# X of levels 0 to 4: a VectorE transpose of 32 by 32 blocks in place of a TensorE transpose and a ScalarE copy

### What does this kernel compute?

```python
    a_kk = jnp.where(strict, jnp.einsum('bhncd,bhnsd->bhncs', k_beta, k) * decay, 0.0)
    eye = jnp.eye(C, dtype=f32)
    t_inv = lax.linalg.triangular_solve(eye + a_kk, jnp.broadcast_to(eye, a_kk.shape),
                                        left_side=True, lower=True, unit_diagonal=True)
    u = jnp.einsum('bhncs,bhnse->bhnce', t_inv, v_beta)
    w = jnp.einsum('bhncs,bhnsd->bhncd', t_inv, k_beta * jnp.exp(g)[..., None])
```

### What was edited?

After levels 0 to 4, VectorE makes X from T with its own transpose, which turns every 32 by 32 block in its place. It does so right behind its update of each batch. TensorE's transposes and ScalarE's copies of these levels go; level 5 keeps them.

```diff
--- before.py
+++ after.py
@@ -40,6 +40,7 @@
 
 UNITS = 5
 LEVELS = 7
+BLOCK_TURNS = 5
 
 ATT_PLACES = (0, 2, 3)
 QK_UNITS = HEADS + KV_HEADS * len(ATT_PLACES)
@@ -369,6 +370,10 @@
     def at_level(p, lvl, b):
 
         return 3 * (LEVELS - 1) * p + 3 * (lvl - 1) + b + 1
+
+    def at_turn(p, lvl, b):
+
+        return 3 * (LEVELS - 1 - BLOCK_TURNS) * p + 3 * (lvl - BLOCK_TURNS) + b + 1
 
     def at_update(p, lvl, b):
 
@@ -737,7 +742,7 @@
                 act.wait_ge(conv_stored[1], 16 * 3 * HEADS // 2)
             def copy_x(lvl, b):
 
-                act.wait_ge(x_turned, at_level(p, lvl + 1, b))
+                act.wait_ge(x_turned, at_turn(p, lvl, b))
                 act.activation(Xm[b][:, :, :], bank[X_BANK[b]][:, 0:batch_n[b] * P].rearrange("p (c n) -> p c n", n=P), ACT.Copy).then_inc(x_copied, 1)
 
             def copy_y(lvl, b):
@@ -745,23 +750,17 @@
                 act.wait_ge(y_mm, at_level(p, lvl, b))
                 act.activation(Ym[b][:, :, :], bank[Y_BANK[b]][:, 0:batch_n[b] * P].rearrange("p (c n) -> p c n", n=P), ACT.Copy).then_inc(ym_copied, 1)
 
-            copy_x(0, 0)
-            copy_x(0, 1)
             gates_to(p, HIGHS_AT["front"])
             for lvl in range(1, LEVELS):
                 copy_y(lvl, 0)
                 copy_y(lvl, 1)
-                if lvl == 1:
-                    copy_x(0, 2)
                 gates_to(p, HIGHS_AT[f"lvl{lvl}"])
                 copy_y(lvl, 2)
-                if lvl < LEVELS - 1:
-                    copy_x(lvl, 0)
-                    copy_x(lvl, 1)
                 if lvl == 4:
                     gate_values(2 * p)
-                if lvl < LEVELS - 1:
-                    copy_x(lvl, 2)
+                if BLOCK_TURNS <= lvl < LEVELS - 1:
+                    for b in range(3):
+                        copy_x(lvl, b)
 
             for s in range(3):
                 for j in range(2):
@@ -1116,6 +1115,21 @@
                 dve.wait_ge(t_upd, at_update(p, lvl - 1, b))
             dve.tensor_tensor(Tm[b][:, :, :], Tm[b][:, :, :], bank[Y_BANK[b]][:, 0:n * P].rearrange("p (u n) -> p u n", n=P), ALU.subtract).then_inc(t_upd, 1)
 
+        def turn_blocks(p, lvl, b):
+
+            n = batch_n[b]
+            if lvl == 0:
+                dve.wait_ge(t_made, 3 * p + b + 1)
+                if p:
+                    dve.wait_ge(oks_mm, p)
+                    dve.wait_ge(ovn_mm, p)
+                elif b == 0:
+                    for i in range(2):
+                        dve.wait_ge(conv_stored[i], 16 * 3 * HEADS // 2)
+            else:
+                dve.wait_ge(t_upd, at_update(p, lvl, b))
+            dve.transpose(Xm[b][:, :, :].rearrange("p u n -> p (u n)"), Tm[b][:, :, :].rearrange("p u n -> p (u n)")).then_inc(x_copied, 1)
+
         def update_x(p, b):
 
             n = batch_n[b]
@@ -1154,6 +1168,7 @@
             dve.tensor_tensor(Tm[b][:, :, :], amat[b][:, :, :], joins[:, 0, :].unsqueeze(1).to_broadcast([P, batch_n[b], P]), ALU.mult).then_inc(t_first, 1)
             dve.wait_ge(t_first, 3 * p + b + 1)
             dve.tensor_tensor(Tm[b][:, :, :], ident[:, :].unsqueeze(1).to_broadcast([P, batch_n[b], P]), Tm[b][:, :, :], ALU.subtract).then_inc(t_made, 1)
+            turn_blocks(p, 0, b)
 
         dve.wait_ge(dm_cast, 3)
         dve.wait_ge(le_in, 32)
@@ -1179,6 +1194,8 @@
                 for b in range(3):
                     if lvl < LEVELS - 1:
                         update_t(p, lvl, b)
+                        if lvl < BLOCK_TURNS:
+                            turn_blocks(p, lvl, b)
                     else:
                         update_x(p, b)
                 lows_to(p, f"lvl{lvl}")
@@ -1581,21 +1598,13 @@
             following = p < PAIRS - 1
             def turn_t(lvl, b):
 
-                if lvl == 0:
-                    pe.wait_ge(t_made, 3 * p + b + 1)
-                else:
-                    pe.wait_ge(t_upd, at_update(p, lvl, b))
+                pe.wait_ge(t_upd, at_update(p, lvl, b))
                 for i in range(batch_n[b]):
                     last = pe.transpose(part(bank[X_BANK[b]], i), Tm[b][:, i, :], ident[:, :])
                 last.then_inc(x_turned, 1)
 
 
-            pe.wait_ge(exponents, 4 * p + 3)
-            turn_t(0, 0)
             gate_rows(ROWS_FRONT // 4)
-            pe.wait_ge(exponents, 4 * p + 4)
-            turn_t(0, 1)
-
             pe.wait_ge(decays, 4 * p + 2)
 
             def level_y(lvl, b):
@@ -1622,17 +1631,18 @@
                 if lvl == 1:
                     pe.wait_ge(own_made, p + 1)
                 level_y(lvl, 1)
-                if lvl == 1:
-                    turn_t(0, 2)
                 gate_rows(1)
                 level_t(lvl, 0)
                 level_y(lvl, 2)
                 level_t(lvl, 1)
-                turn_t(lvl, 0)
+                if lvl >= BLOCK_TURNS:
+                    turn_t(lvl, 0)
                 level_t(lvl, 2)
-                turn_t(lvl, 1)
+                if lvl >= BLOCK_TURNS:
+                    turn_t(lvl, 1)
                 gate_rows(at_point[f"lvl{lvl}"] - 1)
-                turn_t(lvl, 2)
+                if lvl >= BLOCK_TURNS:
+                    turn_t(lvl, 2)
                 if (p, lvl) == (2, 3):
                     ada_sum(4)
             level_y(LEVELS - 1, 0)
```

### What does the profiler show before the change?

How to read it: one execution, slowest core, us unless ns; L and a number is a source line. 1 busy time by engine, 2 the same in 40 slices (tenths; PEclk the granted TensorE clock), 3 DMA queues, 4 the chain that set the end, 5 groups by cost and what they waited for, 6 DMA issues and landing times.

```text
span 1310.6 us, 16414 instructions; the slowest of 8 cores (1289.9 to 1310.6 us)
## 1 busy us (share of the span) xinstructions
PE 1120.3 (85%) x6486; PEld 972.4 (74%) x6486; DVE 982.7 (75%) x1151; ACT 712.2 (54%) x1037; POOL 179.1 (14%) x192
## 2 busy tenths in 40 slices
PE   0522999999999987998898888989996999999995
PEld 0322789999999976887786877868775777777774
DVE  3578658898777758766767767877977889888884
ACT  0301845554345456445455455547767677777773
POOL 0000000242011111421421420610000000000000
PEclk9955899999899986787799998999998999999998
DMA  9999495898678789264254253368998899999992
GB/s 284 339 327 341 158 298 191 248 276 279 204 238 268 233 261 307 79 219 139 97 212 149 100 219 129 143 222 250 345 347 297 276 344 347 333 346 343 333 348 105
DMA packets 47324, 326.80 MB, mean 249 GB/s; under 512 B 5632, under 2 KB 5632, under 8 KB 9744
## 3 DMA queue, kind: packets, MB, share of 16 engines
q1 hardware_dynamic: 42192, 306.59, 69.8%
q0 software_dynamic: 5056, 19.17, 4.7%
HBM read 320.50 MB, written 5.24 MB: 249 GB/s over the span
## 4 chain that ended last, share of the span: by engine, by line
PE 57%; DVE 21%; DMA 10%; ACT 7%; issue 5%; SPq 0%; POOL 0%; DVEq 0%; ACTq 0%; POOLq 0%
PE bank L1330 14%; PE bank L1332 13%; PE bank L1331 13%; DVE w_lo L911 8%; DVE ada_acc L889 5%; DMA raw<-in_adastream_dram 5%; ACT w_hi L509 4%; PE bank L1605 3%; DMA raw<-in_wstream_dram 3%; PE bank L1611 3%; PE bank L1361 2%; DMA raw_late<-in_wstream_dram 2%; PE bank L1589 2%; ACT scaled L536 1%; DVE amat L1139 1%
## 5 line engine op out<-in xcount | busy, mean ns | idle before, releaser
L911 DVE TENSOR_TENSOR w_lo<-raw,w_hi 128x1024 fp32r<-128x1024 f32 x284 | 343.9, 1245 | 85.9 <-ACT w_hi L509 83.1
L509 ACT ACTIVATE w_hi<-raw 128x1024 fp32r<-128x1024 f32 x284 | 290.2, 1055 | 136.7 <-DMA raw<-in_wstream_dram 91.7
L1330 PE MATMUL bank<-w_hi,h_hi 128*128 128x512 f32 x416 | 184.9, 445 | 21.4 <-DVE w_lo L911 16.4
L1330 PE MATMUL bank<-act_hi,w_hi 128*128 128x264 f32 (+1 forms) x640 | 186.2, 291 | 0.0
L1332 PE MATMUL bank<-act_lo,w_hi 128*128 128x264 f32 (+1 forms) x640 | 182.8, 286 | 0.0
L1331 PE MATMUL bank<-act_hi,w_lo 128*128 128x264 f32 (+1 forms) x640 | 182.6, 285 | 0.0
L1332 PE MATMUL bank<-w_lo,h_hi 128*128 128x512 f32 x416 | 172.4, 414 | 0.0
L1331 PE MATMUL bank<-w_hi,h_lo 128*128 128x512 f32 x416 | 172.3, 414 | 0.0
L889 DVE SCALAR_TENSOR_TENSOR ada_acc<-raw,csilu,ada_acc 128x2048 f32<-128x2048 f32 x63 | 148.0, 2348 | 29.6 <-DMA raw<-in_adastream_dram 28.5
L484 POOL TENSOR_TENSOR a_lvl<-amat,joins 128x384 f32<-128x384 f32 (+1 forms) x72 | 106.3, 1492 | 166.5 <-DVE amat L1151 95.9
L1331 PEld LDWEIGHTS bank<-act_hi,w_lo 128*128 128x128 f32 x640 | 123.8, 193 | 0.9
(11 more groups left out here) (298 smaller groups left out, 2035.4 us busy)
## 6 DMA issues: line engine op xcount, KB each, us to landing
raw<-in_wstream_dram SPq DMA_DIRECT2D x128, 1024.0 KB, 9.5
raw<-in_adastream_dram SPq DMA_DIRECT2D x80, 1024.0 KB, 8.1
raw_acc<-in_wstream_dram SPq DMA_DIRECT2D x22, 1024.0 KB, 16.0
raw_late<-in_wstream_dram SPq DMA_DIRECT2D x22, 1024.0 KB, 17.4
raw<-in_mostream_dram SPq DMA_DIRECT2D x14, 1024.0 KB, 13.6
raw_acc<-in_mostream_dram SPq DMA_DIRECT2D x10, 1024.0 KB, 14.8
raw<-in_adalast_dram SPq DMA_DIRECT2D x8, 1024.0 KB, 5.5
raw_late<-in_mostream_dram SPq DMA_DIRECT2D x8, 1024.0 KB, 14.3
```

Source lines behind the costliest of these rows:

```text
L509: act.activation(w_hi[q % 4][:, :], raw[buffer(pos)][:, half * PIECE:(half + 1) * PIECE], ACT.Copy).then_inc(hi_done, 1)
L911: dve.tensor_tensor(w_lo[q % 4][:, :], raw[buffer(POS_W[w])][:, half * PIECE:(half + 1) * PIECE], w_hi[q % 4][:, :].bitcast(FP32), ALU.sub ...
L1330: pe.matmul(out, a_hi, b_hi, start=first, stop=False)
```

### How fast was the old version?

| what | value |
|---|---|
| median of 3 runs | 1360.08 us (1356.87 to 1363.69) |
| span of the profiled execution, slowest core | 1310.6 us |
| spans of the 8 cores | 1289.9 to 1310.6 us |
| TensorE busy | 1120.3 us (85%) |
| VectorE busy | 982.7 us (75%) |
| ScalarE busy | 712.2 us (54%) |
| GpSimd busy | 179.1 us (14%) |
| HBM | 249 GB/s over the span |

### What was expected?

VectorE was taken to bound the fronts and the levels at the faster clock, TensorE those at the lower clock. Fronts +7 us and levels +7 us made 14 us, partly absorbed to +9 us: 1369 us, range 1353 to 1383 us.

### Faster or slower?

New time over old: 1.0177, so slower.

With X of levels 0 to 4 made by VectorE the kernel takes 1382.85 us (median of 5 runs, 1380.74 to 1384.01) against 1359.29 us before (median of 5, 1356.71 to 1363.69). The ratio is 1.0177, with a 95% interval of 1.0155 to 1.0199: slower, by about 24 us.

What follows compares the result with a forecast made beforehand.

Steps and rivals of the forecast that it cites:

- The engine that bounds a level: Levels at the faster clock: VectorE becomes the longer engine, needing 8.1 us where a level took 7.14 us, 1.0 us more.
- The transposes were estimated at 1.7 us a level: VectorE's three added transposes a level: 0.5 to 0.6 us each, 1.7 us with the wait for the update before.
- the opposite case of the prediction: Transposes in half the estimated time, levels following TensorE's 1.3 us saving: 1348 us; faster by over 0.5% had chance 0.18.
- Which levels grow: Levels 2 to 4 of the four head pairs: some seven of the twelve grow by 1.0 us each, +7 us.
- five were expected to lose nothing: Levels at the lower clock: VectorE's 8.1 us stand against 8.20 us of TensorE, nothing gained.
- The front: Stretch before the first level, where VectorE sets the length: 1.7 us more, four times, +7 us.
- The absorption: Over fronts and levels: some of the 14 us will be absorbed, leaving +9 us.
- TensorE's saving: In each level: ten transposes less, about 1.3 us of TensorE's 8.20 us, buying nothing once VectorE is longer.

### Why was the prediction right in direction and too small?

**What the change costs, and the main cause.** The prediction was 1369 us, 9 us more than before, with a range up to 1383 us. The measured 1382.85 us lies inside that range by 0.15 us, but the growth is 24 us and not 9; the direction and the engine were right, the size was not. The kernel got slower by 24 us, because VectorE, busy for all but 0.73 us of a 7.14 us level, was given 1.87 us more of work in each of the levels 1 to 4 and each front (the stretch ahead of level 1). With VectorE's transposes merely added to the kernel before, as dead work, and TensorE's left in place, the time rose by the same 2.00% (1.0174 to 1.0225) as with the change (1.77% and, in a second set of runs, 2.04%). So neither the removal of TensorE's work nor the new order of waits is needed for the loss; the time on VectorE is enough.

**The engine that bounds a level.** The prediction said that VectorE becomes the longer engine and that a level at the full clock goes from 7.14 to 8.1 us. It went to 8.20 us, with VectorE busy for 8.10. That step was right. The transposes were estimated at 1.7 us a level by the nearest operation, an update of T; they take 1.87 us. In the Trainium skill, the Vector Engine (DVE) Microarchitecture Reference (section 3.8) says the transpose sustains one element per cycle per lane. The trace agrees with a fixed time per element: 128 elements more per lane take 0.71 - 0.58 = 0.13 us, 1.0 ns each, and an update of T takes 0.69 - 0.55 = 0.14 us for them. The transpose, at 0.62 us on average, was not faster than the update (0.58 us). So the opposite case of the prediction (a transpose in half the estimated time, 1348 us) is out.

**Which levels grow: the step that failed.** The prediction counted seven of the twelve levels 2 to 4 at 1.0 us each, 7 us, and put levels 1 and 5 at nothing. The sum of the levels 1 to 5 over the four pairs went from 149.0 to 167.5 us, 18.5 us. By the medians of the cores, levels 2 to 4 gave 9.5 us of it, level 1 gave 7.0 us and level 5 gave 2.0 us.

- Level 1 was left out of the count, and it is the largest missing term. It grew most, from 7.60 to 9.35 us, for the same 1.87 us of transposes and for more. In the kernel before, VectorE waited 0.65 and 0.56 us in it, and this idle time was used up. Its pair of multiply-adds for the conditioning sum went from 3.51 to 4.25 us, as it now ran beside GpSimd's masking from start to end. On the two cores shown below that is 1.87 - 1.21 + 0.74 = 1.40 us, of 1.37 us measured (7.49 to 8.86). Up to 0.6 us of the mean is TensorE's clock: with TensorE kept busy by dead work level 1 took 8.76 us.
- Of the levels 2 to 4 five were expected to lose nothing, because TensorE ran at the lower clock and they took over 8 us already. That was read from one core, the slowest of one trace, where five of these twelve took 8.24 us. In that same trace only one other core had such levels in number; on the other six they took 7.1 us, but for one level and levels 3 and 4 of pair 2. In a second trace of the kernel before none of the eight cores had them.
- Eleven of the twelve grew, by 1.07 to 1.27 us. Level 3 of pair 2, which already held a long wait (10.2 to 13.4 us in all), absorbed the added work: its median fell from 13.39 to 10.72 us.
- Level 5 has no transposes of VectorE and still grew by 0.5 us. With VectorE's transposes merely added to the kernel before it didn't (6.66 against 6.85 us). So this part comes from something else in the change; what, was not tested.

Level 1 of pair 2, the kernel before and then the changed one:

```profile
712.17 0.55 DVE L1117 TENSOR_TENSOR Tm<-Tm,bank 128x384 f32<-128x384 f32 x1 [0.65 <-PE bank L1611]
713.27 0.55 DVE L1117 TENSOR_TENSOR Tm<-Tm,bank 128x384 f32<-128x384 f32 x1 [0.56 <-PE bank L1611]
...
714.88 3.51 DVE L903 SCALAR_TENSOR_TENSOR ada_acc<-raw,csilu,ada_acc 128x1024 f32<-128x1024 f32 x2
```

```profile
743.03 0.56 DVE L1116 TENSOR_TENSOR Tm<-Tm,bank 128x384 f32<-128x384 f32 x1
...
746.27 4.25 DVE L902 SCALAR_TENSOR_TENSOR ada_acc<-raw,csilu,ada_acc 128x1024 f32<-128x1024 f32 x2
```

**The front.** The prediction added 1.7 us a front, 7 us in all. With the change at level 0 alone a front grew from 20.75 to 23.30 us, and the four fronts from 81.2 to 90.8 us, 9.6 us in all. With the whole change it was 23.19 us. That is the transposes' 1.87 us, less 0.6 us, as the split of weights at the front's end took 1.67 us in place of 2.28 (GpSimd's masking ran beside all of it in both kernels, so why it got shorter isn't shown), and plus TensorE's clock: the longer waits for VectorE, 3.91 and 3.23 us, left TensorE idle, and the products behind them ran at a granted clock of 0.50 in place of 1.00. With dead TensorE work in these waits a front was 23.19 - 21.86 = 1.33 us shorter and level 1 0.6 us shorter, 7.5 us in the sum of fronts and levels. The prediction had no term for the clock, nor for the 0.6 us that the split gave back: it had 1.7 us a front where 2.5 were measured. The Trainium skill, TensorE: Matmul & The Clock Gate (section Why this matters for your kernels) warns that idle gaps between bursts of products bring the clock down to the lower level; the two gaps here agree with it. The fall doesn't hang on TensorE's lighter load: with VectorE's transposes merely added and TensorE's kept, waits of 1.70 and 1.66 us, with three transposes between them, came before the same slow products, and the front took 23.15 us. In the kernel before, waits of 1.25 and 1.66 us at that place were followed by products at 1.00.

**The absorption.** The prediction took 5 of its 14 us (7 for the fronts, 7 for the levels) off again, without a row that showed where. The only absorption found is the 2.7 us of level 3 of pair 2, and the sum of the levels holds it already; what is between the levels and the next front took 129.3 us before and 131.8 us with the change. The sum at the stages is 9.2 (fronts) + 18.5 (levels) = 27.7 us. The time rose by 24 us in the first set of runs and, as the mean of the runs that enter the ratio, from 1319.97 to 1346.85 us, 27 us, in the second. That 27.7 meets 27 so closely is in part luck: the two traces come from two sets of runs, and between and outside these stages they differ by another 8 us.

**TensorE's saving.** 200 transposes less were said to buy nothing. The prediction priced ten of them at 1.3 us; the kernel before has 42.1 us for 240, 1.75 us for ten. With the dead VectorE transposes in place, having TensorE's as well costs no measurable time net, so this was right. It is a balance, and not nothing in each stage: without TensorE's transposes level 2 was 0.52 us shorter, and levels 1 and 5 were 0.80 and 0.68 us longer. The limit is deeper than the prediction saw: when X was not made at all in levels 1 to 4, levels took 6.85 us, with VectorE still full, though 6.41 us had been counted. Its pair of multiply-adds had grown from 3.51 to 4.24 us; it now ran beside GpSimd's masking for its whole length.

**Left open.** In a run without X in levels 1 to 4, level 5 waited longer, and one such wait was for a transfer (3.92 us); how much of the 1.19% that this kernel still loses is transfers and how much is the clock was not taken apart. How the 27.7 us split exactly between VectorE's time and TensorE's clock is open too: 7.5 us went with the dead TensorE work. The rest is put down to VectorE's time, since dead VectorE transposes alone cost as much; level 5's part has no cause shown. The granted clock of the runs timed for the kernel before in the first set is not on record, so the 24 us there can't be split by stage.

### What carries over to other kernels?

Before work is moved between engines, read from one period of the loop how much idle time the receiving engine has; the mean busy share (75% here) hides a loop in which it is full. Here 0.73 us was free and 1.87 us was put in, and the loop grew by about the difference (1.06 us), in nearly every round. Read it on every core, too: the slowest core of one trace had slow levels that six others lacked. And an engine left waiting longer may run its next products at half the clock; here that happened with TensorE's own work cut and with it kept, so it is a further price of lengthening VectorE.

### What did the runs show of the hardware?

- VectorE's transpose of 32 by 32 blocks of 4-byte elements, SBUF to SBUF, takes 0.71 us for 128x512 and 0.58 us for 128x384, no less than the update of T, which subtracts as many elements from PSUM (0.69 and 0.55 us).
- VectorE's work slows beside GpSimd's. The same pair of 128x1024 multiply-adds took 2.47 us in level 5, where GpSimd masks nothing, 3.51 us in a level of the kernel before, where the masking began 0.69 us after it, and 4.25 us where GpSimd's masking ran beside all of it. How the two share what they contend for was not measured.
- TensorE's transposes of float32 count for its clock. Behind a wait of 2.01 us and six products, twenty dead ones began at a granted clock of 0.50 (421 ns each) and ended at 1.00 (272 ns each); a product of 128x512 behind them took 0.40 us, behind a wait of 3.23 us 0.63 us. In the Trainium skill, TensorE: Matmul & The Clock Gate (Part 4) says of the transpose mode that it doesn't count as busy in the same way for the clock gate. For these float32 transposes the trace shows otherwise, and the measurement decides.
